# One raw slot given to the high parts, with conversion one unit further ahead

## The edit

The thirteen remaining raw slots leave out slot 9, and the order of the others stays. A fifth high slot, which starts at the same address as raw slot 9 and which the units of the middle stage already use, joins the four of the late units. Both leads rise by one.

```diff
-_later = [1, 5, 12, 9, 6, 11, 10, 7, 13, 2, 3, 8, 4, 0]
-assert sorted(_later) == list(range(ALL_RAW))
-RAW_SLOT = [4, 0, 1, 2, 3, 0, 1, 2, 3, 0, 1, 2, 2, 3, 4, 0] + [_later[n % ALL_RAW] for n in range(N_T - N_MID)]
+_later = [1, 5, 12, 6, 11, 10, 7, 13, 2, 3, 8, 4, 0]
+assert sorted(_later) == [n for n in range(ALL_RAW) if n != 9]
+RAW_SLOT = [4, 0, 1, 2, 3, 0, 1, 2, 3, 0, 1, 2, 2, 3, 4, 0] + [_later[n % len(_later)] for n in range(N_T - N_MID)]
...
-HI_SLOT += [(2, 3, 1, 0)[n % 4] for n in range(N_T - N_MID)]
+HI_SLOT += [(2, 3, 4, 1, 0)[n % 5] for n in range(N_T - N_MID)]
...
-        HI_AHEAD, LO_AHEAD = 4, 3
+        HI_AHEAD, LO_AHEAD = 5, 4
```

## What the kernel has to compute

```python
def half_ffn(x, g, w_gate, w_up, w_down):
    h = rms_norm(x, g)
    return x + 0.5 * ((jax.nn.silu(h @ w_gate) * (h @ w_up)) @ w_down)

def c_mixer(h, buf, w_in, w_conv, w_out):
    bg, cg, u = jnp.split(h @ w_in, 3, axis=-1)
    v = cg * u
    ...
    return (bg * y) @ w_out, ext[:, L:]

# layer 0: half_ffn, attention and HGRN2 mixer, half_ffn; layer 1: half_ffn, c_mixer, half_ffn; final rms_norm
```

## Baseline

| | before |
|---|---|
| median of 3 executions | 981.84 us (979.38 to 985.05) |
| profiled execution, its own time | 981.73 us |
| its span, slowest core (core 1) | 980.2 us |
| spans of the 8 cores | 962.7 to 980.2 us |
| TensorE busy / VectorE / ScalarE | 93% / 70% / 53% of the span |
| HBM read | 187.91 MB |

### Profiler output for the unedited kernel

One profiled execution on the slowest core, in us unless ns is written; L12 is line 12 of the kernel. 1 busy time (PEld: TensorE's weight loads), 2 busy tenths in 40 slices (PEclk: granted clock), 3 DMA queues, 4 the chain that ended last, 5 costly groups with the idle time before them and its releaser, 6 DMA issues.

```text
span 980.2 us, 15983 instructions; the slowest of 8 cores (962.7 to 980.2 us)
## 1 busy us (share of the span) xinstructions
PE 908.6 (93%) x5741; PEld 727.0 (74%) x5741; DVE 683.0 (70%) x799; ACT 516.0 (53%) x610; POOL 47.1 (5%) x51
## 2 busy tenths in 40 slices
PE   4999999999999998999999987899999999989892
PEld 4999999999999998877576585566556655555651
DVE  4779984458998663366622624889888988977791
ACT  5745552125555343453521342877787768766661
POOL 0000000000000000301143000000000000100000
PEclk9999999999999999999977957899999999989997
DMA  7413333423332732632275099899999999999920
GB/s 223 147 42 102 99 87 98 125 80 103 94 108 72 200 123 93 202 122 77 66 196 158 8 329 347 299 333 343 344 319 343 338 335 327 343 329 338 352 111 11
DMA packets 34972, 190.28 MB, mean 194 GB/s; under 512 B 4526, under 2 KB 4568, under 8 KB 18319
## 3 DMA queue, kind: packets, MB, share of 16 engines
q1 hardware_dynamic: 31632, 175.15, 54.4%
q0 software_dynamic: 3264, 14.12, 4.8%
HBM read 187.91 MB, written 0.89 MB: 193 GB/s over the span
## 4 chain that ended last, share of the span: by engine, by line
PE 79%; DVE 6%; issue 6%; DMA 5%; ACT 3%; SPq 1%; DVEq 0%; ACTq 0%
PE banks L646 12%; PE banks L647 12%; PE banks L648 12%; PE banks L1692 6%; PE banks L1694 6%; PE banks L1693 6%; PE banks L481 5%; PE banks L483 5%; PE banks L482 5%; DMA sb_t_raw<-in_w_t 3%; DVE sb_t_lo L614 2%; DMA sb_x<-in_x 1%; PE banks L1973 1%; PE banks L1959 1%; ACT sb_t_hi L608 1%
## 5 line engine op out<-in xcount | busy, mean ns | idle before, releaser
L614 DVE TENSOR_TENSOR sb_t_lo<-sb_t_raw,sb_t_hi 128x2048 fp32r<-128x2048 f32 (+2 forms) x131 | 293.0, 2261 | 49.0 <-ACT sb_t_hi L608 48.8
L608 ACT ACTIVATE sb_t_hi<-sb_t_raw 128x2048 fp32r<-128x2048 f32 (+2 forms) x131 | 247.1, 1897 | 99.4 <-PE banks L648 69.8
L646 PE MATMUL banks<-sb_t_hi,sb_x_hi 128*67 128x512 f32 (+1 forms) x336 | 129.8, 386 | 9.5 <-DVE sb_x_lo L1544 8.2
L647 PE MATMUL banks<-sb_t_lo,sb_x_hi 128*67 128x512 f32 (+1 forms) x336 | 128.6, 383 | 0.0
L648 PE MATMUL banks<-sb_t_hi,sb_x_lo 128*67 128x512 f32 (+1 forms) x336 | 128.5, 382 | 0.0
L483 PE MATMUL banks<-sb_a_hi,sb_w_lo 128*128 128x258 f32 x352 | 99.8, 283 | 0.0
L481 PE MATMUL banks<-sb_a_hi,sb_w_hi 128*128 128x258 f32 x352 | 99.5, 283 | 0.2 <-DVE sb_a_lo L1201 0.2
L482 PE MATMUL banks<-sb_a_lo,sb_w_hi 128*128 128x258 f32 x352 | 99.4, 282 | 0.0
L1692 PE MATMUL banks<-sb_sum_hi,sb_w_hi 128*128 128x258 f32 x288 | 82.1, 285 | 3.8 <-DVE sb_gate L1217 2.2
L1693 PE MATMUL banks<-sb_sum_lo,sb_w_hi 128*128 128x258 f32 x288 | 81.5, 283 | 0.0
L1694 PE MATMUL banks<-sb_sum_hi,sb_w_lo 128*128 128x258 f32 x288 | 81.4, 283 | 0.0
(11 more groups left out here) (387 smaller groups left out, 1919.8 us busy)
## 6 DMA issues: line engine op xcount, KB each, us to landing
sb_t_raw<-in_w_t SPq DMA_DIRECT2D x127, 1024.0 KB, 18.4
sb_w_raw<-in_w_group SPq DMA_DIRECT2D x36, 512.0 KB, 4.2
sb_raw<-in_w SPq DMA_DIRECT2D x16, 384.0 KB, 3.8
sb_raw<-in_w SPq DMA_DIRECT2D x16, 320.0 KB, 4.4
sb_raw<-in_w SPq DMA_DIRECT2D x8, 512.0 KB, 5.3
sb_x<-in_x SPq DMA_DIRECT2D x4, 516.0 KB, 9.7
sb_t_raw<-in_w_t SPq DMA_DIRECT2D x2, 768.0 KB, 7.4
sb_t_raw<-in_w_t SPq DMA_DIRECT2D x2, 576.0 KB, 6.5
```

The lines of the kernel that those rows point to most:

```text
L608: nc.scalar.activation(t_hi[HI_SLOT[n]][:, 0:chunks * width], t_raw[RAW_SLOT[n]][:, 0:chunks * width], ACT.Copy).then_inc(S("unit_hi"), 1)
L614: nc.vector.tensor_tensor(t_lo[RAW_SLOT[n]][:, 0:chunks * width], t_raw[RAW_SLOT[n]][:, 0:chunks * width], t_hi[HI_SLOT[n]][:, 0:chunks * ...
L646: nc.tensor.matmul(out, token_hi(k), wh, start=first and i == 0, stop=False)
L647: nc.tensor.matmul(out, token_hi(k), wl, start=False, stop=False)
```

## On the chip

The kernel now needs 0.68% more time.

The changed kernel took 988.92 us against 981.55 us for the kernel before, medians of 20 executions each. The ratio is 1.0068, with a 95% interval of 1.0045 to 1.0091: slower by 6.7 us (4.4 to 8.9).

A forecast was written before the change was run, and what follows sets the result against it. From 560 us on TensorE was taken to set the pace, the weight stream close behind. 981.8 us plus 2 to 3 us of lost prefetch, less 0.3 us of low-part waits, gave about 984; predicted 983.5 us, range 977 to 990.

The forecast's parts named there:

- the extra unit of lead is neutral: From 560 us on: a high part still waits for the same earlier unit, so ScalarE's 51.2 us of slot waits give TensorE nothing.
- the 2.3 us that it might save: From 560 us to the end: TensorE's waits for VectorE's low parts, 2.3 us in all, the most the lead could win directly.
- one unit less of prefetch: Last feed-forward stage: a 1.05 MB unit less in the ring, landings some 3 us later, 2 to 3 us reaching the end.
- the refill would be cut short: Ring refill while TensorE is short of work: one slot fewer, so the stream saturates one unit, some 3 us, later.
- the dwindling of the reserve of landed units: Last feed-forward stage: TensorE's reserve is used up; ScalarE already waits 15.7 us for transfers, TensorE 2.0 us in 5 waits.
- The way to the other side: Lead bridges ScalarE's transfer waits, saving 2.3 us and some stage turns, another 3 us, prefetch loss hidden: 976.5 us; faster 0.16.

## Review

### Why the prediction was right about the way and the range, and wrong about the main cause

- **Main cause.** The change made the kernel 6.7 us slower (ratio 1.0068, 1.0045 to 1.0091). In the profiles nearly all of it lies in the last feed-forward stage (99.9 to 105.5 us). There the longer lead, by which ScalarE and VectorE convert weight units further ahead of TensorE, put the inner product of a block (gate times up, made by VectorE and then transposed by TensorE) behind the conversion of a weight unit that had not landed and that TensorE did not need yet. TensorE's wait for that product rose from 0.6 to 4.9 us a core, and behind the longest wait (3.8 us) its clock was at half speed for some 6 us. With the same slots and leads, and the inner product and the activation's high part put ahead of that conversion, the kernel took 1.0002 of the time before (0.9974 to 1.0030). The whole time alone does not rank lead and slot: with the leads put back it was 1.0054 (1.0023 to 1.0086), with the slot put back 1.0043 (1.0007 to 1.0078). That the lead weighs more is read from the stage and from this change of order.
- **The step that failed: that the extra unit of lead is neutral.** The prediction weighed the lead only by the 2.3 us that it might save, and found that with five slots a unit waits for the same place as with four. For the slots that holds: ScalarE waited for them 51.2 us before and 55.0 after. But both leads also say where conversions stand in ScalarE's and VectorE's fixed order, and the work that TensorE needs next stands behind them. Where units have long landed this costs nothing: ScalarE waited for no transfer in the first two feed-forward stages, and they kept their length (100.1 and 97.5 us, against 100.1 and 97.0). Where they are late, each further unit of lead is one more landing, 3.2 us here (925.8 to 928.95), in front of TensorE's next input. With the leads kept long and all fourteen slots, the stage still took 103.0 us and TensorE waited 3.5 us a core. On the slowest core of the changed kernel the activation's high part began at 930.90 us, when ScalarE came to the end of the high part of the unit that landed at 928.95 (929.08 to 931.00), though it needed nothing of that unit. That ScalarE's and VectorE's queues run strictly in order is also what the Trainium skill says (PSUM — Partial Sum Buffer, Engine vs sequencer instructions), and this trace agrees.
- **The term that was there but smaller: one unit less of prefetch.** 2 to 3 us were forecast, from landings some 3 us later. In the last feed-forward stage unit 124 landed 1.1 us later after the stage's start than before (75.0 and 73.9 us). With both leads put back and thirteen slots the stage took 101.7 us, with the other order 101.2: 1.3 to 1.8 us more than 99.9. That the refill would be cut short was right: from 595 to 620 us the transfer engines were at 0.77 in the mean of the cores, 0.94 before. The 0.89 from 620 to 645 us, from which the prediction took it, was that of one core; the mean there was 0.97 before and 0.96 after. The time alone does not fix the size: 1.0054 (1.0023 to 1.0086) with the leads back, 1.0002 (0.9974 to 1.0030) with the other order.
- **Why it shows in the last stage only.** The prediction said that this stage would feel it and took the dwindling of the reserve of landed units as given. It does not dwindle evenly. A load of 268 KB in 67 rows (the gain of the final norm) is issued between units 111 and 112, and unit 112 lands 16.1 us behind unit 111 in the mean of the cores, where about 3 us is the rule. With that load moved behind the last unit the jump is gone (3.1 us), ScalarE waits for no transfer (14.7 us before, 18.1 in the changed kernel) and TensorE for no inner product and no low part of a unit in that stage, and the changed kernel and the one before need 1.0006 (0.9982 to 1.0030) and 1.0011 (0.9987 to 1.0035) of the time before.
- **The way to the other side.** That a longer lead would bridge the places where ScalarE stands in front of a transfer was the wrong way round. It did take away TensorE's waits for low parts in that stage (0.5 us a core to none), and gave back 4.3 us in the waits for the inner product.
- **The time.** Some 2 us more than before were forecast (983.5 after 981.8) and 6.7 came. That lies inside 977 to 990, and in the outcome "slower by over 0.5%", which was given a chance of 0.22, while 0.62 went to a change of less than that. The sum was a slot term of 2 to 3 us, which measured 1.3 to 1.8 us in the stage, and a lead term of nothing, which measured 3.8 us with the leads put back and 3.1 with the slot put back. The way came out right for the smaller of the two reasons; that the range holds the time is owed to its width.

### What to carry to other kernels

A lead is not only a depth of buffering: on an engine that works in a fixed order, each unit further ahead is one more thing that must have arrived before the urgent small work behind it starts. Put that small work ahead of the farthest conversion, and look at what the trace shows behind a wait for a transfer, not only at the wait. When a stage is bound by landings, list the landings one by one: a single jump, with an odd small load issued just ahead of it, may be the whole reserve.

### What the runs showed of the hardware

- A load of 67 rows of 4,096 bytes held up the stream behind it by far more than its size. At some 335 GB/s its 268 KB would be 0.8 us, an estimate; the landings behind it came some 13 us late (16.1 less 3.1 us), while the transfer engines of the changed kernel's slowest core stayed at 0.99 to 1.01 and 330 to 359 GB/s from 885 to 905 us. In the trace of the kernel before, core 1, its 67 packets run from 879.8 to 895.9 us, 0.24 us apart in the mean. With the load behind the stream they still take 10.5 us on the changed kernel's slowest core (one begins each 0.155 us and takes 0.159 us), so they run one after another. That looks like one transfer engine that does them all while the other fifteen go on to later units, of which none is complete without that engine's part. The Trainium skill (DMA: Bandwidth & Descriptors, Why a DMA increments its semaphore by 16 and not by 1) has the rule: a DMA issued in this way uses the largest number of engines up to 16 that divides its outer dimension, which for 67 rows is one. The trace's packets agree with it; a kernel with the rows split otherwise was not run.
- The clock after a wait was not the same each time. After 3.8 us of standing the changed kernel's slowest core had 0.50 granted from 935 to 940 us. In the kernel with all fourteen slots and long leads, the slowest core's clock stayed at 1.00 through a wait of 3.5 us, and in the kernel with both leads put back it was 0.83 and 0.82 from 925 to 935 us around a wait of 1.7 us. What decides between these was not tried.
